# Expert biases by VectorE from a copy on all partitions, two of twelve low parts by GpSimd, and scatter-adds into the output tensor

**Profile.** How to read it: one execution, slowest core, us unless ns; L and a number is a source line. 1 busy time by engine, 2 the same in 40 slices (tenths; PEclk the granted TensorE clock), 3 DMA queues, 4 the chain that set the end, 5 groups by cost and what they waited for, 6 DMA issues and landing times. The chain is left out here.

```text
span 2409.7 us, 30230 instructions
## 1 busy us (share of the span) xinstructions
PE 2252.0 (93%) x10196; PEld 1804.1 (75%) x10196; DVE 1585.0 (66%) x1757; ACT 1300.4 (54%) x1525; POOL 296.8 (12%) x391
## 2 busy tenths in 40 slices
PE   5888799899999999999789999999999999999996
PEld 4777577566566688888667888888888888888884
DVE  4677634444333433433549889888888988988983
ACT  5444434234222343323237777777777777777772
POOL 1323210200122100000111110110110111011010
PEclk9999899999899999999779999999999999999998
DMA  4101043211111223334549999999999999999983
GB/s 173 52 32 48 1 141 104 95 61 53 35 35 35 96 96 131 131 96 141 220 165 356 377 377 374 374 371 371 370 378 374 381 367 376 374 374 368 377 339 123
DMA packets 89236, 526.72 MB, mean 219 GB/s; under 512 B 13236, under 2 KB 14260, under 8 KB 38360
## 3 DMA queue, kind: packets, MB, share of 16 engines
q1 hardware_dynamic: 79960, 500.76, 54.8%
q0 software_dynamic: 9216, 25.18, 4.8%
HBM read 511.21 MB, written 25.95 MB: 223 GB/s over the span
## 5 line engine op out<-in xcount | busy, mean ns | idle before, releaser
L1919 DVE TENSOR_TENSOR moe_lo<-moe_raw,moe_hi 128x2048 fp32r<-128x2048 f32 x380 | 850.5, 2285 | 12.3 <-ACT moe_hi L1912 12.3
L1912 ACT ACTIVATE moe_hi<-moe_raw 128x2048 fp32r<-128x2048 f32 x380 | 728.4, 1919 | 167.7 <-PE bank L1930 160.8
L1928 PE MATMUL bank<-moe_hi,moe_XTh 128*128 128x512 f32 x1024 | 404.6, 395 | 0.0
L1929 PE MATMUL bank<-moe_lo,moe_XTh 128*128 128x512 f32 x1024 | 404.3, 395 | 0.0
L1930 PE MATMUL bank<-moe_hi,moe_XTl 128*128 128x512 f32 x1024 | 404.0, 394 | 0.0
L166 ACT ACTIVATE unit_hi<-unit_raw 128x1024 fp32r<-128x1024 f32 x116 | 122.5, 1059 | 281.3 <-DMA unit_raw<-in_w_units 266.0
L172 DVE TENSOR_TENSOR unit_lo<-unit_raw,unit_hi 128x1024 fp32r<-128x1024 f32 x116 | 141.5, 1224 | 180.7 <-ACT unit_hi L166 177.9
L1930 PEld LDWEIGHTS bank<-moe_hi,moe_XTl 128*128 128x128 f32 x1024 | 193.5, 189 | 44.6
L1929 PEld LDWEIGHTS bank<-moe_lo,moe_XTh 128*128 128x128 f32 x1024 | 193.5, 189 | 44.4
L1928 PEld LDWEIGHTS bank<-moe_hi,moe_XTh 128*128 128x128 f32 x1024 | 194.0, 189 | 40.4
L1928 PE MATMUL bank<-moe_hi,moe_aTh 128*128 128x512 f32 x512 | 200.2, 391 | 2.1 <-DVE moe_aTl L2040 2.1
(11 more groups left out here) (345 smaller groups left out, 3674.0 us busy)
## 6 DMA issues: line engine op xcount, KB each, us to landing
moe_raw<-in_w_moe SPq DMA_DIRECT2D x384, 1024.0 KB, 7.0
unit_raw<-in_w_units SPq DMA_DIRECT2D x116, 512.0 KB, 3.5
da_slab<-in_w_qkv SPq DMA_DIRECT2D x8, 1536.0 KB, 6.4
x_sb<-in_x SPq DMA_DIRECT2D x4, 512.0 KB, 5.3
yda_d<-y_daT SPq DMA_DIRECT2D x1, 2048.0 KB, 7.0
y_daT<-in_blocks_qk SPq DMA_DIRECT2D x1, 2048.0 KB, 7.9
y_daT<-yda_d SPq DMA_DIRECT2D x1, 2048.0 KB, 8.2
y_daT<-in_x SPq DMA_DIRECT2D x1, 2048.0 KB, 9.8
```

Of the source, the lines that this page charges most:

```text
L1912: nc.scalar.activation(HI[ring(n, pos)][:], RAW[pos][:], ACT.Copy).then_inc(s_hi, 1)
L1919: nc.vector.tensor_tensor(LO[pos][:], RAW[pos][:], HI[ring(n, pos)][:].bitcast(F32), ALU.subtract).then_inc(s_lo, 1)
L1928: nc.tensor.matmul(bank[:], xh[:, x], HI[ring][:, w], start=start and k == 0, stop=False)
L1929: nc.tensor.matmul(bank[:], xh[:, x], LO[pos][:, w], start=False, stop=False)
```

**Timings so far.**

| what | value |
|---|---|
| time, median of 3 runs | 2413.44 us (2406.4 to 2418.58) |
| time of the profiled execution | 2411.28 us |
| span of the profile | 2409.7 us |
| TensorE busy over the span | 2252.0 us (93%) |
| VectorE, ScalarE, GpSimd busy over the span | 1585.0, 1300.4, 296.8 us |
| granted TensorE clock, mean | 0.962 |
| landing of a weight unit, 1400 to 1800 us: min, median, max | 4.8, 7.0, 9.2 us |
| last scatter-add issued by GpSimd at | 2391.67 us |
| copy of the sum to the output issued at | 2400.93 us |

**Task.**

```python
def moe_ffn(xn, router_w, router_b, w_gate_up, b_gate_up, w_down, b_down):
    logits = xt @ router_w + router_b                 # 512 tokens, 32 experts
    top_v, top_i = lax.top_k(logits, TOP_K)           # 4 experts for each token
    top_w = jax.nn.softmax(top_v, axis=-1)
    ...
    h = lax.ragged_dot(xs, w_gate_up, group_sizes) + b_gate_up[e_sorted]
    gate, up = h[:, :D_FF], h[:, D_FF:]
    gate = jnp.minimum(gate, SWIGLU_LIMIT)
    up = jnp.clip(up, -SWIGLU_LIMIT, SWIGLU_LIMIT)
    a = (up + 1.0) * (gate * jax.nn.sigmoid(SWIGLU_ALPHA * gate))
    y = lax.ragged_dot(a, w_down, group_sizes) + b_down[e_sorted]
    y = y * top_w.reshape(-1)[order][:, None]
    out = jax.ops.segment_sum(y, tok, num_segments=T)

h = h + moe_ffn(rms_norm(h, ffn_norm_g), ...)
```

**Change tried.** Each expert's bias row of 2048 values is loaded to all 128 partitions, into two buffers in turn. VectorE adds the gate half to the bank and writes it to `sg`, where ScalarE applies the activation in place, and adds the up half (and the 1.0 that was prepared in the bias row before) ahead of the clamp, which is now an instruction of its own. The four bias matmuls of an expert, the GpSimd copies that chose their row and the preparation of the split bias in `stage_mix` go away. Units 1 and 6 of each expert get their low part from GpSimd. The scatter-add goes to the output tensor itself and drops entries without a token; `stage_sum`, the spare rows and their list entries go away.

```diff
@@ stage_mix
+            sp.wait_ge(s_add, START + 2 * KT)
+            sp.dma_start(K.moe_bias[0][:], A["b_gu"][0:1, :].broadcast_to([P, 2 * FF])).then_inc(K.s_bias[0], 16)
...
@@ stage_moe
+    POOLED = (1, 6)
+    BY_DVE = [pos for pos in range(12) if pos not in POOLED]
...
     def lo(dve, n, pos):
-        if not exists(n, pos):
+        if not exists(n, pos) or pos in POOLED:
             return
...
+    def lo_pool(pool, n, pos):
+        hold(K, pool, s_hi, count(n, pos))
+        nc.gpsimd.tensor_tensor(LO[pos][:], RAW[pos][:], HI[ring(n, pos)][:].bitcast(F32), ALU.subtract).then_inc(s_plo, 1)
...
-        nc.tensor.matmul(Hb[j][:], sel[par][:], K.moe_bias[:, j * HF:(j + 1) * HF], start=True, stop=False)
         for half in range(2):
             done, pos, ring = places[half]
-            unit(pe, done, pos, ring, Hb[j], XTh[par], XTl[par], 4 * half, False, half == 1)
+            unit(pe, done, pos, ring, Hb[j], XTh[par], XTl[par], 4 * half, half == 0, half == 1)
...
-    def silu(act, n, half, ready):
-        act.wait_ge(s_use, ready)
-        if not (isinstance(n, int) and n == 0 and half == 0):
-            act.wait_ge(s_a, n * 2 + half)
-        nc.scalar.activation(sg[:], Hb[2 * half][:], ACT.Silu, scale=ALPHA).then_inc(s_sg, 1)
+    def load_bias(sp, e, par):
+        sp.dma_start(bias[par][:], A["b_gu"][ds(e, 1)].broadcast_to([P, 2 * FF])).then_inc(s_bias[par], 16)
+
+    def add_gate(dve, n, par, half, ready, loaded):
+        dve.wait_ge(s_bias[par], loaded)
+        dve.wait_ge(s_use, ready)
         if not (isinstance(n, int) and n == 0 and half == 0):
             dve.wait_ge(s_a, n * 2 + half)
-        nc.vector.tensor_scalar(um[:], Hb[2 * half + 1][:], 1.0 - LIMIT, 1.0 + LIMIT, ALU.max,
-                                ALU.min).then_inc(s_cl, 1)
+        nc.vector.tensor_tensor(sg[:], Hb[2 * half][:], bias[par][:, 2 * half * HF:(2 * half + 1) * HF],
+                                ALU.add).then_inc(s_ga, 1)
+
+    def silu(act, n, half):
+        act.wait_ge(s_ga, n * 2 + (half + 1))
+        nc.scalar.activation(sg[:], sg[:], ACT.Silu, scale=ALPHA).then_inc(s_sg, 1)
+
+    def swiglu(dve, n, par, half, ready):
...
+        nc.vector.scalar_tensor_tensor(um[:], Hb[2 * half + 1][:], 1.0, bias[par][:, (2 * half + 1) * HF:(2 * half + 2) * HF],
+                                       ALU.add, ALU.add).then_inc(s_up, 1)
+        dve.wait_ge(s_up, n * 2 + (half + 1))
+        nc.vector.tensor_scalar(um[:], um[:], 1.0 - LIMIT, 1.0 + LIMIT, ALU.max, ALU.min).then_inc(s_cl, 1)
...
     def late(pool, n, entries):
...
-        nc.gpsimd.indirect_dma_start(K.acc, bass.IndirectOffsetOnAxis(ap=LS[:, 1:2], axis=0), y[:], None,
-                                     compute_op=ALU.add).then_inc(s_sc, 16)
+        nc.gpsimd.indirect_dma_start(A["out"], bass.IndirectOffsetOnAxis(ap=LS[:, 0:1], axis=0), y[:], None,
+                                     bounds_check=S - 1, oob_is_err=False, compute_op=ALU.add).then_inc(s_sc, 16)
...
@@ the queue of SyncE, one expert
+                    elif pos == 4:
+                        sp.wait_ge(s_a, n * 2)
+                        load_bias(sp, n + 1, 1 - par)
                     sp.wait_ge(s_use, count(n, pos))
                     load(sp, n if pos in DOWN else n + 1, pos)
                     if first and pos == 1:
                         sp.wait_ge(s_h1, 2 * TT)
-                        sp.dma_start(K.acc[0:S, :].rearrange("(t p) d -> p t d", p=P), h1).then_inc(K.s_acc, 16)
+                        sp.dma_start(A["out"].rearrange("(t p) d -> p t d", p=P), h1).then_inc(K.s_acc, 16)
...
@@ GpSimd, one expert
-            def turn(n, par, more):
+            def turn(n, more):
+                lo_pool(pool, n, 6)
                 if more:
                     fetch(pool, n + 1, listed(n + 1))
-                    bias_row(pool, n + 1, 1 - par, n + 1, n * 12)
                 late(pool, n - 1, listed(n - 1))
+                if more:
+                    lo_pool(pool, n + 1, 1)
...
-def stage_sum(K, ctx):
-    nc, A = K.nc, K.A
-    s_out = K.sem("sum_stored")
-    with nc.Block() as block:
-        @block.sync
-        def _(sp):
-            sp.dma_start(A["out"], K.acc[0:S, :]).then_inc(s_out, 16)
-            sp.wait_ge(s_out, 16)
```

More of the change, by code:

```diff
@@ L1430, in stage_mix @@
                           for i, n in enumerate(("val", "row", "rowl", "ex")))
-    ss, rs, rk, den, tokf, pad = (rt(n, 7904 + i * 8, m) for i, (n, m) in enumerate(
-        (("ss", TT), ("rs", TT), ("rk", TT), ("den", TT), ("tokf", TT), ("pad", 1))))
+    ss, rs, rk, den, tokf = (rt(n, 7904 + i * 8, m) for i, (n, m) in enumerate(
+        (("ss", TT), ("rs", TT), ("rk", TT), ("den", TT), ("tokf", TT))))
     cnt, nbk, off, lim = (rt(n, 7952 + i * 8, m, parts=NE) for i, (n, m) in enumerate(
@@ L1435, in stage_mix @@
     (s_wx, s_xhi, s_xlo, s_c, s_ss, s_rs, s_hn, s_hd, s_tr, s_trk, s_lg, s_ind, s_pos, s_ex, s_exd, s_rw, s_oh, s_li,
-     s_first, s_nb, s_off, s_cb, s_cbT, s_b1, s_bh, s_mhi, s_mlo) = (K.sem("rt_" + n) for n in (
+     s_first, s_nb, s_off, s_cb, s_cbT, s_mhi, s_mlo) = (K.sem("rt_" + n) for n in (
          "out_units", "out_units_hi", "out_units_lo", "const", "sumsq", "rstd", "hn", "hn_stored", "hnT", "hnT_kept",
          "logits", "chosen", "places", "shifted", "exp", "told", "spots", "listed", "first", "blocks", "offsets",
-         "shares", "sharesT", "bias_up", "bias_hi", "moe_hi", "moe_lo"))
-    CONSTS = 16 * 16
+         "shares", "sharesT", "moe_hi", "moe_lo"))
+    CONSTS = 12 * 16
     b_k = lambda a: a.unsqueeze(1).broadcast_to([P, TOPK, TT, NE])
@@ L1474, in _ @@
                     refill(K, sp, *unit(it * 3 + (ML0 // RING + 1 + Q0), u))
-            for dst, name in ((braw[0:NE, :], "b_gu"), (braw[NE:2 * NE, :], "b_gu"), (gf[:], "g_ffn"), (rw[:], "rw"),
+            for dst, name in ((gf[:], "g_ffn"), (rw[:], "rw"),
                               (rbias[:], "rb"), (rev[:], "rev"), (eb[:], "eb"), (tri[:], "tri"), (iota[:], "iota"),
-                              (tokf[:], "tokf"), (pad[:], "pad"), (lim[:], "lim"), (bdn[:], "b_dn"), (K.rec[:], "rec"),
-                              (K.orec[:], "orec"), (K.moe_pick[:], "pick")):
+                              (tokf[:], "tokf"), (lim[:], "lim"), (bdn[:], "b_dn"), (K.rec[:], "rec"),
+                              (K.orec[:], "orec")):
                 sp.dma_start(dst, A[name]).then_inc(s_c, 16)
@@ L1694, in _ @@
             pool.wait_ge(s_add, START + 2 * KT)
-            chain(nc.gpsimd.memset(K.moe_bias[64:P, :].bitcast(F32), 0.0))
             chain(nc.gpsimd.memset(K.moe_Xg[:], 0.0))
-            pool.wait_ge(s_c, CONSTS)
-            for e in range(2):
-                nc.gpsimd.tensor_copy(K.moe_sel[e][:], K.moe_pick[:, e:e + 1].broadcast_to([P, P]))
             for t in range(TT):
@@ L1712, in _ @@
                                          bounds_check=S - 1, oob_is_err=False).then_inc(K.s_Xg, 16)
-            pool.wait_ge(s_first, 3)
+            pool.wait_ge(s_first, 2)
             chain.restart()
@@ L1755, in _ @@
             dve.wait_ge(s_c, CONSTS)
-            for j in (1, 3):
-                op = nc.vector.tensor_scalar(braw[:, j * 512:(j + 1) * 512], braw[:, j * 512:(j + 1) * 512], 1.0, None, ALU.add)
-            op.then_inc(s_b1, 1)
             def add(n, t):
@@ L1821, in _ @@
             nc.vector.tensor_scalar(into(0), rb2[:], -1.0, float(FAR), ALU.mult, ALU.add).then_inc(s_first, 1)
-            dve.wait_ge(s_first, 1)
-            chain(nc.vector.scalar_tensor_tensor(rb2[:], gap[:], pad[:], tok, ALU.mult, ALU.subtract))
-            nc.vector.tensor_scalar(into(1), rb2[:], -1.0, pad[:], ALU.mult, ALU.add).then_inc(s_first, 1)
             nc.vector.tensor_copy(into(2).bitcast(F32), K.banks[3][:, NE:2 * NE]).then_inc(s_first, 1)
@@ L1859, in stage_moe @@
     Xg, LG = K.moe_Xg, K.moe_LG
-    sel = K.moe_sel
+    bias, s_bias = K.moe_bias, K.s_bias
     h1 = K.h1.rearrange("p (t d) -> p t d", t=TT)
@@ L1863, in stage_moe @@
     Hb, Yb, Tb = K.banks[0:4], K.banks[4:6], K.banks[6:8]
[L1864 to L1867, removed]
+    (s_hi, s_lo, s_use, s_LS, s_XT, s_XTh, s_XTl, s_ga, s_sg, s_up, s_cl, s_a, s_aT, s_aTh, s_aTl,
+     s_ys, s_sc, s_LO, s_bd, s_h1, s_plo) = (K.sem("moe_" + n) for n in (
+         "unit_hi", "unit_lo", "unit_used", "list_late", "XT", "XT_hi", "XT_lo", "gate_added",
+         "silu", "up_added", "up_clipped", "a", "aT", "aT_hi", "aT_lo", "y", "scattered", "over_list", "bias_down", "h1", "unit_lo_pool"))
     CAPPED = ALPHA * LIMIT / (1.0 + math.exp(-ALPHA * LIMIT))
@@ L1870, in stage_moe @@
     B = 12 * NE + 4
+    POOLED = (1, 6)
+    BY_DVE = [pos for pos in range(12) if pos not in POOLED]
+    BL = len(BY_DVE) * NE + 3
     ORDER = (0, 1, 2, 3, 8, 9, 10, 11, 4, 5, 6, 7)
@@ L1887, in exists, with lo_ready @@
         return True
+    def lo_ready(n, pos):
+        if isinstance(n, int) and n == 0:
+            return s_lo, max(BY_DVE.index(pos) + 1, 6) if pos in BY_DVE else 6
```

(110 more changed lines are left out.)

15 lines of the change are left out of this document (removed).

**Forecast.** The prediction took the DMA engines, full with the added bias load, as the expert loop's new limit: 2413 + 37 for 31 experts - 12 for the loads' lead - 9 for the closing copy = 2429, taken as 2427 us, range 2370 to 2441.

**Effect.** New time over old: 1.0592, so slower.

The changed kernel took 2555.53 us (median of 4 runs, 2552.92 to 2564.13) against 2412.64 us for the kernel before: a ratio of 1.0592 (95% interval 1.0568 to 1.0617), 143 us slower. Nearly everything ahead of the expert loop is as it was: over the first 1160 us TensorE is busy 1050.6 us, before 1049.3. The loss lies in the loop. An expert now takes 40.3 us (258 loads of 1 MB in 800 us, thirteen to an expert) instead of 35.8. From the first weighted result (`moe_y`) to the last, 31 experts later, it is 1247.1 us instead of 1107.1, which are 140 us; up to the first it is 11 us more, and behind the last 9 us less.

The account below looks back on a forecast made before the run.

Parts of the forecast that it names:

- the bias load of 1 MB an expert: In the expert loop, a thirteenth load of its size on the full DMA weight queue, costing 2.67 us an expert.
- That VectorE loses two subtractions, gains four passes and so stays below the pace: In the expert loop, VectorE drops two subtractions of 2.285 us, gains four passes over 512 columns, and stays below the pace.
- That a DMA share of 99.6% is a real limit, so that an expert becomes 37.0 us: In the expert loop, full DMA queues make an expert 35.6 + 2.67 - 1.3 = 37.0 us, 1.2 longer.
- The spread of the landings, read as the sign of a full queue: Weight units land evenly 4.8 to 9.2 us after issue, as in a queue needing a whole expert to work off a scatter.
- That four bias matmuls off TensorE's path give 28 us: In the expert loop, four bias matmuls of 0.22 us leave TensorE: 0.9 us an expert, 28 us in all.
- That the closing copy gives 9 us: At the kernel's end, the closing copy, issued 8.8 us before the end, goes and gives back 9 us.
- The way named for the other side: DMA engines still have room, TensorE keeps the pace: 2413 - 28 - 9 = 2376 us; faster by over 0.5% had 0.37.

**Why the prediction was wrong.**

The forecast was 2427 us, slower by 14, because the bias load of 1 MB an expert would make the DMA engines the limit. Slower was right by luck: the load that was to make it slower cost at most some 7 us, and the size was ten times too small. It is a coincidence too that the kernel came out at 2435.5 us, near the forecast, once GpSimd subtracted nothing, for there VectorE set the pace and not the DMA engines.

- **The main cause.** The kernel is 143 us slower mainly because GpSimd's subtraction of a weight unit, 5.2 us on record, stops a VectorE subtraction that meets it: one of VectorE's in each expert took 6.7 us instead of 2.29. With all twelve low parts back on VectorE and the rest of the change kept, the kernel took 2435.5 us instead of 2555.5, so the two subtractions cost 120 us. They do so because VectorE had become part of every step: in the kernel before, ScalarE applied SiLU straight from TensorE's bank, while now it waits for VectorE's gate add, and ScalarE's next copies and VectorE's next low parts wait behind that. This hold of 4.4 us came out at TensorE as a stop of 3.45 us and some matmuls at half clock. With the same two subtractions put into the kernel before alone, TensorE never stopped in the steady loop, an expert took 35.75 us as before, and the time rose by 10 us, most of it in the loop's start.
- **That VectorE loses two subtractions, gains four passes and so stays below the pace: the step that failed first.** GpSimd's two subtractions were given no price at all. The sum of VectorE's busy times was fair for its own passes, but it left out the hold, which took back all that was taken off (with ten subtractions VectorE was busy 33.9 us an expert, with all twelve 33.7), and it left out that an engine whose steps wait for another in a fixed order needs more than its busy time. With no GpSimd subtraction at all VectorE was busy 33.7 us an expert and waited 2.8 us for ScalarE: 36.5 of the 36.6 us of an expert, above TensorE's 34.9 and the 35.75 of before. That is 28 us from the first weighted result to the last, of which the shorter end gives back 9: most of the remaining 23 us.
- **That a DMA share of 99.6% is a real limit, so that an expert becomes 37.0 us: wrong.** With all low parts on VectorE the thirteen loads of an expert went through in 36.6 us at a share of 1.00 and 387 GB/s, where the kernel before moved 372 GB/s at the same share; and with the bias loads taken out of that kernel an expert still took 36.62 us instead of 36.63 (the ratio to the kernel before was 1.0077 instead of 1.0095, not clear of the uncertainty). Taking them out of the changed kernel left 2548.7 us (one run). The spread of the landings, read as the sign of a full queue, is in the changed kernel too (4.7 to 9.4 us, before 4.8 to 9.2), where the DMA share was 0.95. Whether the loads would fit into TensorE's 34.9 us was not seen, since no run came that low.
- **That four bias matmuls off TensorE's path give 28 us: not realised.** They went, and TensorE's own work is 0.9 us an expert shorter, but TensorE no longer set the pace in any variant that had the biases on VectorE.
- **That the closing copy gives 9 us: right**; the stretch after the last weighted result went from 19.5 to 10.5 us.
- **The way named for the other side**, that the DMA engines still had room and the kernel would come out at 2376 us, had its first half right. Room for the loads did not help, because the pace had gone to VectorE.
- **My first account of the hold fell in part.** I took the hold to sit at one unit and to reach TensorE by one way only. With GpSimd left only the other unit's subtraction, the kernel still took 2510.3 us: the hold, 7.75 us long, had moved to that subtraction. With the low part of `a` made ahead of the gate's add it took 2633.2 us: both subtractions met VectorE, 9.4 us of hold an expert in place of 4.1. The holds are shown in the traces; how they fall follows from where VectorE happens to be, and was not forecast.

**What to carry to other kernels.**

Work handed from VectorE to GpSimd need not be taken off VectorE when both read their operands from SBUF: here the two subtractions given away left VectorE as busy as before. Look for the VectorE instructions with two SBUF inputs that run beside it, and count as a possible wait nearly the whole of GpSimd's instruction (here 4.4 us of 5.2 on record). Before putting an engine between two others that did not need it, add its waits in program order to its busy time, since a small delay that an engine with slack absorbs is passed on by one that has none. And a DMA share of 1.00 was not yet a limit here; only a transfer taken away or added showed that.

**What the runs showed of the hardware.**

- The hold is complete in these traces (VectorE's held subtraction ends 2.2 us after GpSimd's), and which engine is held is not read off the recorded starts: with only unit 1 on GpSimd, VectorE's subtraction is on record from 1726.36 us and GpSimd's from 1726.79, and it was VectorE that waited until GpSimd had ended at 1731.94. Records of GpSimd are rough, so the order may have been the other one; what decides it stays open.
- VectorE's gate add, which reads one operand from PSUM and one from SBUF, took its usual 0.69 us in the middle of a subtraction of GpSimd (at 1708.10 us, GpSimd on record from 1705.16 to 1710.57): it was not held. The Trainium skill, "SBUF — State Buffer", section "Who interferes with whom", says so of VectorE instructions with at most one SBUF input outside certain modes, and the trace agrees.
- The hold goes both ways. GpSimd's copy of 128x4 integers took 0.19 us in the kernel before (at 1724.93 us, while VectorE stood idle). In the changed kernel it took 2.25 us: it began at 1724.55 us, as VectorE's held subtraction got going, and both ended at 1726.8. It does not take a GpSimd subtraction ahead of it: with all low parts on VectorE the same copies took 0.38 to 2.29 us, and one from 1708.49 us ended at 1710.17, when VectorE's subtraction had ended at 1710.12.
- After the stop of 3.45 us the first matmuls were still 0.23 us apart; those 0.43 us apart began 1.5 us later and went on for 3.4 us, and the full clock came back while TensorE was working on.
- The DMA engines showed a share of 1.00 at 372 GB/s and at 387 GB/s, and 0.97 at 358 GB/s when one load in thirteen was gone: the share rises and falls much less than the bytes do.
